# Two blocks in one pass for the first two experts, and down weights in 8 KB rows

### What is the reference?

```python
top_val, top_e = lax.top_k(h @ w_router + b_router, 4)
gates = softmax(top_val)
# for the tokens of expert e:
gate, up = split(x @ w_gu[e] + b_gu[e], 2)          # w_gu[e]: 1024 x 2048
gate, up = minimum(gate, 7), clip(up, -7, 7)
act = (up + 1) * gate * sigmoid(1.702 * gate)
y = act @ w_down[e] + b_down[e]                     # w_down[e]: 1024 x 1024
out[token] += gates[token, e] * y
```

### What does the change do?

For experts 0 and 1 a pass now works on two blocks: each chunk is multiplied with both before it is counted as used, with a gather, a selection and an output for each. The number of passes of these experts is half of their blocks, rounded up. The other experts keep blocks of 32. The down weights are loaded so that each partition takes two neighbouring rows of the matrix, 8 KB in one piece, in place of two pieces of 4 KB; to match, the activations are transposed by every other column.

```diff
         def dn_src(e, j):
-            return A["w_down"][0, bass.ds(e, 1), 256 * j:256 * j + 256, :].rearrange("a (r p) n -> p (a r) n", p=P)
+            return A["w_down"][0, bass.ds(e, 1), 256 * j:256 * j + 256, :].rearrange("a (p r) n -> p (a r n)", r=2)
+
+        def every_other(t, i):
+
+            return t.rearrange("p (n r) -> p r n", r=2)[:, i, :]
...
                 for i in range(2):
-                    last = pe.transpose(bank[1][:, P * i:P * i + P], act_s[:, P * i:P * i + P], C("ident"))
+                    last = pe.transpose(bank[1][:, P * i:P * i + P], every_other(act_s, i), C("ident"))
...
             def gather_first():
 
                 pe.wait_ge(first_picked, 1)
                 pe.wait_ge(token_acc, len(TOKEN_TILES))
-                gather_rows(acc, acc2, first_pick)
+                gather_rows(acc, acc2, first_pick, 0)
+                gather_rows(acc, acc2, first_pick, 1).then_inc(picked, 1)
 
             gather_first()
-            turn_gathered(0)
+            turn_gathered_pair(0)
...
+            GU_BANK = (1, 3)
+
+            def expert_pair(at):
+
+                n = pe.snap(blocks_done)
+                pe.wait_ge(bias_ready, n + 1)
+                pe.wait_ge(selT_ready, n + 1)
+                for b in range(2):
+                    for j in range(REPS):
+                        last = pe.matmul(bank[GU_BANK[b]][CAP * j:CAP * j + CAP, :], ebias[0:96, :], quarter(bgu, j),
+                                         start=True, stop=False)
+                last.then_inc(bias_used, 1)
+                pe.wait_ge(xg_ready, n + 1)
+                for k in range(KB):
+                    w = chunk_arrived(0, at, k)
+                    for b in range(2):
+                        for j in range(REPS):
+                            last = pe.matmul(bank[GU_BANK[b]][CAP * j:CAP * j + CAP, :], xgT[:, KB * b + 4 * (k % 2) + k // 2, :],
+                                             quarter(w, j), start=False, stop=(k == KB - 1))
+                    if k < KB - 1:
+                        last.then_inc(chunk_used, 1)
+                    if k == 3:
+                        pe.wait_ge(gates_picked, n + 1)
+                        pe.wait_ge(y_ready, n + 1)
+                        pe.wait_ge(pair_added, n * 5 + 1)
+                        turn_sel(2).then_inc(pair_turned, 1)
+                last.then_inc(gu_done, 1)
+                pe.wait_ge(pair_selT, n + 1)
+                pe.wait_ge(added, n * 5 + 1)
+                pe.wait_ge(pair_added, n * 5 + 1)
+                pe.wait_ge(late_in, 16 * LATE)
+                combine()
+                gather_pair(n + 1)
+                pe.wait_ge(act_ready, n + 1)
+                for i in range(2):
+                    pe.transpose(bank[1][:, P * i:P * i + P], every_other(act_s, i), C("ident"))
+                pe.wait_ge(pair_act, n + 1)
+                for i in range(2):
+                    last = pe.transpose(bank[1][:, 256 + P * i:256 + P * i + P], every_other(act2, i), C("ident"))
+                last.then_inc(act_turned, 1)
+                turn_gathered_pair(n + 1)
+                pe.wait_ge(added, n * 5 + 2)
+                pe.wait_ge(actT_ready, n + 1)
+                for i in range(4):
+                    w = chunk_arrived(0, at, KB + i).rearrange("p (r n) -> p r n", r=2)
+                    for r in range(2):
+                        f = 2 * i + r
+                        for b in range(2):
+                            for j in range(REPS):
+                                last = pe.matmul(bank[2 + b][CAP * j:CAP * j + CAP, 0:256],
+                                                 actT[:, 2 * b + r, CAP * i:CAP * i + CAP], w[:, r, 256 * j:256 * j + 256],
+                                                 start=(f == 0), stop=(f == KB - 1))
+                    if i < 3:
+                        last.then_inc(chunk_used, 1)
+                last.then_inc(down_done, 1)
+                pe.wait_ge(pair_gates, n + 1)
+                pe.wait_ge(xg_ready, n + 2)
+                turn_sel(0).then_inc(sel_turned, 1)
+                pe.wait_ge(pair_y, n + 1)
+                pe.wait_ge(added, n * 5 + 6)
+                combine_other()
+                pe.reg_add(blocks_done, blocks_done, 1)
+
             for at in range(FIRST):
-                expert(0, at, at)
+                n_passes = pe.value_load(nblk_at[0:1, at:at + 1], min_val=1, max_val=MORE // 2 + 1)
+                with pe.Fori(0, n_passes):
+                    expert_pair(at)
...
-                    sp.dma_start(dst.rearrange("p (r n) -> p r n", r=2), dn_src(e, j - KB)).then_inc(s, 16)
+                    sp.dma_start(dst, dn_src(e, j - KB)).then_inc(s, 16)
```

More of the change, by code:

```diff
@@ L55 @@
 CONST = {}
-RESIDENT = (("ident", 128), ("slot4", 128), ("diag4", 128), ("iota", 32), ("eye4", 32), ("steps", MORE + 2), ("zero", 1),
+RESIDENT = (("ident", 128), ("slot4", 128), ("diag4", 128), ("iota", 64), ("eye4", 32), ("steps", MORE + 2), ("zero", 1),
             ("seat", 30))
@@ L115, in const_table @@
     put("seat", np.argsort(places)[None, :].repeat(P, 0))
-    put("iota", np.arange(32)[None, :].repeat(P, 0))
+    put("iota", np.arange(64)[None, :].repeat(P, 0))
     return c
@@ L245, in build @@
         nblk_row, sum_row = ring[0:1, L0 + 736:L0 + 768], ring[0:1, L0 + 768:L0 + 800]
-        total_f = ring[0:1, L0 + 800:L0 + 801]
+        total_f = ring[0:1, L0 + 800:L0 + 802]
+        passes_f = ring[0:1, L0 + 804:L0 + 804 + FIRST]
         acc = carve(keep, 0, 2, D)
@@ L253, in build @@
         selT = carve(keep, 4608, 3 * P)
-        pick = carve(keep, 4992, 3, CAP)
-        group_mean = keep[:, 5120:5120 + P]
+        pick = carve(keep, 4992, 3, 2 * CAP)
+        group_mean = keep[:, 5184:5184 + P]
+        selT2 = carve(keep, 5312, 3 * P)
+        gate2, sig2, up2, act2 = (carve(keep, 5696 + 256 * i, 256) for i in range(4))
+        y2_s = carve(keep, 6720, 256)
+        xg_both = carve(keep, 6976, 512)
         order = keep[:, 7488:7520].bitcast(I32)
@@ L263, in build @@
         act_s = carve(keep, 8448, 256)
[L264 to L268, removed]
+        actT = carve(keep, 8704, 4, P)
+        xg_s = xg_both[:, 0:256]
+        xgT = carve(keep, 9216, 2 * KB, CAP)
+        y_s = carve(keep, 9728, 256)
+        first_pick = carve(keep, 8768, 3, 2 * CAP)
         eq = carve(keep, 7680, 3 * TOPK, NE)
@@ L282, in build @@
         gcol = keep[:, R0 + 560:R0 + 563]
+        rcol2 = keep[:, R0 + 598:R0 + 601]
         ebias = keep[:, R0 + 564:R0 + 580].bitcast(BF16)
         ebias_src = keep[:, R0 + 580:R0 + 596].bitcast(BF16)
-        total_blocks = keep[0:1, R0 + 596:R0 + 597].bitcast(I32)
+        rest_blocks, first_passes = (keep[0:1, R0 + 596 + i:R0 + 597 + i].bitcast(I32) for i in range(2))
         ln3, ln3_s = carve(ring, 4 * SLOT, 2, D), carve(ring, 5 * SLOT, 2, 256)
@@ L310, in build @@
         token_acc = sem("token_acc")
+        rank_taken = sem("rank_taken")
         roped = sem("roped")
@@ L364, in build @@
         gu_done = sem("gu_done")
+        pair_sig_in = sem("pair_sig_in")
+        pair_sig = sem("pair_sig")
+        pair_dve = sem("pair_dve")
+        pair_act = sem("pair_act")
+        pair_turned = sem("pair_turned")
+        pair_selT = sem("pair_selT")
+        pair_gates = sem("pair_gates")
+        pair_y = sem("pair_y")
+        pair_comb = sem("pair_comb")
+        pair_added = sem("pair_added")
+        pair_step = sem("pair_step")
         sig_in = sem("sig_in")
@@ L1038, in _, with combine_part @@
             pe.reg_mov(blocks_done, 0)
-            def combine_part(c, j, at, col):
+            def combine_part(c, j, at, col, sel=selT, y=y_s):
                 rows = slice(CAP * j, CAP * j + CAP)
-                return pe.matmul(bank[at][:, col:col + 256], selT[rows, P * c:P * c + P], y_s[rows, :], start=True, stop=True)
+                return pe.matmul(bank[at][:, col:col + 256], sel[rows, P * c:P * c + P], y[rows, :], start=True, stop=True)
             def combine_samples(at):
@@ L1054, in combine, with combine_other @@
                             last.then_inc(comb, 1)
+            def combine_other():
+                pe.matmul(bank[2][:, 256:512], selT2[:, 2 * P:3 * P], y2_s, start=True, stop=True).then_inc(pair_comb, 1)
+                for c in range(2):
+                    for j in range(REPS):
+                        last = combine_part(c, j, COMB_BANK[j], 256 * c, selT2, y2_s)
+                        if c:
+                            last.then_inc(pair_comb, 1)
             def combine_last(n):
@@ L1065, in combine_last, with gather_rows, gather_pair @@
                 pe.matmul(bank[3][:, 256:258], group_mean, small[:, 20:22], start=True, stop=True).then_inc(fin_sum, 1)
-            def gather_rows(whole, samples, chosen):
+            def gather_rows(whole, samples, chosen, b):
+                at, own = 256 * b, slice(CAP * b, CAP * b + CAP)
                 for c in range(2):
                     for j in range(REPS):
```

(192 more changed lines are left out.)

3 lines of the change are left out of this document (1 added, 2 removed).

### Where does the old version spend its time?

How to read it: one execution, slowest core, us unless ns; L and a number is a source line. 1 busy time by engine, 2 the same in 40 slices (tenths; PEclk the granted TensorE clock), 3 DMA queues, 4 the chain that set the end, 5 groups by cost and what they waited for, 6 DMA issues and landing times.

```text
span 1374.2 us, 30586 instructions
## 1 busy us (share of the span) xinstructions
PE 1223.5 (89%) x11598; PEld 632.3 (46%) x11599; DVE 409.0 (30%) x923; ACT 313.0 (23%) x653; POOL 235.8 (17%) x536
## 2 busy tenths in 40 slices
PE   8999999999979998879797898999999897979884
PEld 6787766777554443324242332344444232423221
DVE  3335733415243222212221221232223122212215
ACT  0035433214233222112121211222222121212111
POOL 2000010000013222112121211223222221212121
PEclk9999999999989999989898988999999898989897
DMA  9326589436974999999999999999999999999995
GB/s 314 124 96 236 188 279 344 146 139 239 393 308 175 415 418 417 418 417 417 418 418 418 418 419 416 396 417 414 418 405 419 418 416 417 418 418 418 418 418 227
DMA packets 118463, 481.89 MB, mean 351 GB/s; under 512 B 8266, under 2 KB 41842, under 8 KB 85554
## 3 DMA queue, kind: packets, MB, share of 16 engines
q1 hardware_dynamic: 116498, 475.61, 87.3%
q0 software_dynamic: 1728, 5.53, 1.2%
q10 hardware_dynamic: 192, 0.13, 0.0%
HBM read 475.60 MB, written 5.64 MB: 350 GB/s over the span
## 4 chain that ended last, share of the span: by engine, by line
PE 41%; SPq 26%; DMA 25%; DVE 3%; issue 3%; ACT 2%; DVEq 0%; ACTq 0%
DMA ring<-in_w_down 23%; SPq L1221 15%; PE bank L543 13%; SPq L1219 9%; PE bank L1126 9%; PE bank L1151 5%; PE bank L552 3%; PE bank L533 3%; PE bank L1071 1%; PE bank L1042 1%; DMA ring<-in_cache_mem_v 1%; DMA ring<-in_cache_v 1%; PE bank L1045 1%; PE bank L693 1%; PE bank L1075 1%
## 5 line engine op out<-in xcount | busy, mean ns | idle before, releaser
L1126 PE MATMUL bank<-ring,keep 128*32 128x512 f32 x3264 | 420.6, 652 | 78.3 <-DMA ring<-in_w_gu 78.3
L1126 PEld LDWEIGHTS bank<-ring,keep 128*32 128x32 f32 x3264 | 103.5, 113 | 356.9 <-DMA ring<-in_w_gu 189.3
L2349 DVE TENSOR_SCALAR keep<-bank 128x256 f32<-128x256 f32 x51 | 21.7, 425 | 706.5 <-PE bank L1126 706.5
L1151 PE MATMUL bank<-ring,keep 128*32 128x256 f32 x3264 | 192.8, 381 | 18.5 <-DMA ring<-in_w_down 16.9
L1477 ACT ACTIVATE keep<-bank 128x256 f32<-128x256 f32 (+6 forms) x306 | 109.2, 391 | 362.8 <-PE bank L1151 171.2
L1151 PEld LDWEIGHTS bank<-ring,keep 128*32 128x32 f32 x3264 | 106.4, 110 | 90.2 <-DMA ring<-in_w_down 32.7
L2338 DVE TENSOR_TENSOR keep<-keep,bank 128x512 f32<-128x512 f32 (+1 forms) x255 | 143.5, 627 | 3.3 <-PE bank L1042 3.3
L1435 POOL TENSOR_SCALAR keep<-keep 128x128 f32<-128x128 f32 x156 | 121.6, 791 | 11.2 <-POOL keep L1431 11.2
L1816 ACT ACTIVATE keep<-keep 128x256 f32<-128x256 f32 x51 | 21.3, 417 | 444.7 <-DVE keep L2349 444.7
L1431 POOL COPY keep<-keep 128x3 f32 x52 | 9.7, 187 | 611.2 <-PE bank L1094 611.2
L543 PE MATMUL bank<-keep,ring 128*128 128x288 f32 x384 | 96.2, 412 | 1.7 <-DVE keep L452 1.1
(11 more groups left out here) (238 smaller groups left out, 884.0 us busy)
## 6 DMA issues: line engine op xcount, KB each, us to landing
ring<-in_w_gu SPq DMA_DIRECT2D x256, 1024.0 KB, 20.4
ring<-in_w_down SPq DMA_DIRECT2D x128, 1024.0 KB, 23.0
ring<-in_w_in SPq DMA_DIRECT2D x12, 1024.0 KB, 9.2
ring<-in_w_mkv SPq DMA_DIRECT2D x8, 1024.0 KB, 9.5
ring<-in_cache_k SPq DMA_DIRECT2D x16, 512.0 KB, 7.3
ring<-in_cache_v SPq DMA_DIRECT2D x16, 512.0 KB, 6.5
ring<-in_cache_mem_k SPq DMA_DIRECT2D x8, 1024.0 KB, 4.9
ring<-in_cache_mem_v SPq DMA_DIRECT2D x8, 1024.0 KB, 13.1
```

Source lines behind the costliest of these rows:

```text
L1126: last = pe.matmul(bank[1][CAP * j:CAP * j + CAP, :], xgT[:, 4 * (k % 2) + k // 2, :], quarter(w, j), start=False, stop=(k == KB - 1))
L1151: last = pe.matmul(bank[2][CAP * j:CAP * j + CAP, 0:256], actT[:, r, CAP * i:CAP * i + CAP], w[:, r, 256 * j:256 * j + 256], start=(f == 0 ...
```

### How fast was the old version?

| | |
|---|---|
| median of 3 runs | 1377.08 us (1376.87 to 1377.22) |
| the profiled execution | 1376.03 us |
| its span | 1374.2 us |
| PE busy | 1223.5 us (89%) |
| DVE, ACT, POOL busy | 409.0, 313.0, 235.8 us |
| HBM read | 475.60 MB, 350 GB/s over the span |
| gate/up weights | 256 transfers of 1 MB |
| down weights | 128 transfers of 1 MB |

### What was expected?

Weight transfers at some 415 GB/s were taken as the bound, so the end follows the first freed chunk plus fixed bytes; 11 us of earlier start less holes left about 7 us: 1370 us, range 1364.5 to 1375.5.

### Faster or slower?

Change in run time: -1.2%.

The changed kernel takes 1361.02 us (median of 4 runs, 1360.44 to 1365.67) against 1377.15 us before: a ratio of 0.9884, with a 95% interval of 0.9862 to 0.9907, so 16 us less. The first profiled execution is the one of 1365.67 us, with a span of 1363.8 us, 10.4 us under the span before.

The account below looks back on a forecast made before the run.

Parts of the forecast that it names:

- The 8 KB pieces should bring nothing.: Down-weight loads: 8 KB pieces gain nothing, though gate/up weights in 8 KB rows ran at 421 GB/s, the mixture at 415.
- The earlier release: Start of the weight stream: expert 0's first pass frees chunks, first issue near 422 us instead of 433.12, 11 us gained.
- The holes: Weight stream around pair passes: a 1.5 us gap, again for expert 1, and under 1 us between the passes.
- The pair's middle: Between a pair's gate/up and down stages: about 7 us, against 4.2 us for one block.
- The pairs as a whole: Experts 0 and 1 with two blocks a pass: the earlier start less the holes, net gain about 7 us.
- The way to slower: Pair's serial middle and end each some 5 us longer, holes outgrow 11 us, kernel ends at 1381 us; slower: chance 0.09.

### Why was the prediction right in its direction and wrong in its size?

The kernel became 14 to 16 us faster where 7 us were forecast, and the measured 1361.02 us lies under the forecast range. One term of the sum was set to nothing and is worth more than all the others together.

- **"The 8 KB pieces should bring nothing."** This is the step that failed, and it is the main cause of the outcome: on the old kernel, the 8 KB pieces with their transposes, and nothing else, took it from 1376.81 to 1368.73 us, 8.1 us less. The forecast cited the very evidence, though from a single stretch of 10 us: gate/up weights, in rows of 8 KB, ran at 421 GB/s by themselves, and the mixture with down weights in rows of 4 KB at 415. It gave the difference no price. But the stream lasts some 920 us, so 1% of its rate is 9 us. With the change the mixture runs at 421.9 GB/s in place of 417.6 (119.3 us in place of 120.5 us for four experts).
- **The rate follows the number of pieces.** Against 8 KB pieces, 4 KB pieces cost 0.61 us for two experts and 2 KB pieces of the same rows 1.80 us (61.45 against 59.65). Two experts have eight transfers of down weights; if the 16 transfer engines share the pieces evenly, each has 8 further pieces in one transfer at 4 KB and 24 at 2 KB, which makes an estimated 9.5 and 9.3 ns for a piece. With 4 KB pieces of the neighbouring rows, and the transposes of the changed kernel, it took 0.9956 of the old kernel's time; with 4 KB pieces of distant rows and plain transposes 0.9960. So neither where the rows lie nor the transposes make the difference.
- The Trainium skill (DMA: Bandwidth & Descriptors, section "Why small descriptors are slow (HBM only)") gives a fixed price of about three cycles for each packet, and 32 bytes of description for each DMA operation. An estimate from that page, with its 32 bytes a cycle at 850 MHz, is four cycles or 4.7 ns; the runs here agree in kind, with about twice that.
- **The earlier release: right at the full clock.** The forecast had the first transfer into a freed slot issued 11 us sooner. Measured from the router's product, it comes 29.85 us after it in the old kernel and 18.96 us after it with pairs, 10.9 us sooner, when the first gather (the matmuls that pick the first blocks' rows) runs at the full clock of 2.4 GHz. That was so in two of the five profiles of kernels with pairs. In the other three the granted clock was 0.50 there, the 16 matmuls of a gather took 1.93 or 1.94 us in place of 1.07, and the gain was 7.7 to 8.2 us. The forecast counted the gather at the full clock only.
- **The holes: right in kind.** The forecast let the stream run dry while a pair is between its two stages, and gave back about 4 us for it. With pairs and the old 4 KB loads the stream takes 2.8 us longer from first issue to last landing than before (923.3 against 920.6 us), with dips to 283 and 274 GB/s. The pair's middle took 6.2 us where 7 were forecast.
- **The pairs as a whole: about right.** Without the 8 KB loads they gave 5.1 us (1376.81 to 1371.75, ratio 0.9960, interval 0.9945 to 0.9976) where 7 were forecast. An estimate from the profiles, the earlier issue less the 2.8 us, is 8 us with the gather at the full clock and 5 with the slow one.
- **The way to slower did not come about.** It needed holes of more than 11 us; the stream became less than 3 us longer.

### What carries over to other kernels?

Where one stream of transfers sets the pace for most of the kernel, a difference of 1% between two stretches of it can be the largest term there is: compare the rate of stretches that move pieces of different length before calling a layout free. Longer contiguous pieces were had here at no measurable cost by letting each partition take neighbouring rows and permuting the other operand to match, in a transpose that was there anyway. When the end is set by such a stream, there are two other handles: when it starts, and where it runs dry; count the start with the clock that the engine really has there.

### What did the runs show of the hardware?

- A contiguous piece costs about 9.4 ns on its transfer engine beyond its bytes, an estimate that shares the pieces evenly over 16 engines, and this shows between 4 KB and 8 KB: 417.6 and 421.9 GB/s for a mixture in which a third of the bytes changes its piece length, and 409.5 GB/s with that third in 2 KB pieces.
- TensorE's granted clock at one and the same place differed between executions of one kernel: the first gather ran at 1.2 GHz in one profile and at 2.4 GHz in another, which moved the first issue of the stream by about 3 us. In both the clock had fallen while TensorE had little to do (2.4 us busy of 10 at 400 to 410 us in the slow case, 3.5 in the fast one); it was back at 1.00 at 424 us in the slow case and at 414 us in the fast one. The attention part ahead of it also ended up to 4 us apart over the profiles (router's product at 402.55 to 406.49 us), so single executions of these kernels don't settle differences of a few microseconds.
